# A tile's ranks behind the next step's scores, and VectorE's masks and sums ahead of a tile's places

## The chip, the cores and the metric

One Trainium2 chip, one of its cores. The time is device microseconds of one execution. TensorE is called PE in the profile's rows, VectorE DVE, ScalarE ACT, GpSimd POOL and SyncE SP.

## The reference

One decoder layer over 1024 tokens of width 1024, all in float32: sliding-window attention (16 query heads over 4 key heads, window 128, a sink per head), and behind it a mixture of 32 experts of which each token takes 4.

```
h = rmsnorm(x) * (1 + sc_m) + sh_m
scores = q . k + rel_bias, masked to the window, blocks of 128 queries against 256 keys
probs = softmax([scores, sink])[:-1];   m = (probs . v) @ w_o + b_o
x = x + g_m * m
h = rmsnorm(x) * (1 + sc_f) + sh_f
logits = h @ w_r + b_r;  top 4 of 32, gates = softmax of the four
every token is put into the lists of its four experts; each expert: clamped SwiGLU of x @ w_in, @ w_out
x = x + g_f * sum over the four of gate * expert(token);  out = rmsnorm(x)
```

## The kernel before, in words

The kernel has a stage for the queries, keys and values, an attention stage, a short stage that finishes the lists of the experts, and the stage of the 32 experts, whose weights stream in. The change lies in the attention stage.

The attention stage is a loop over steps `u` from 0 to STEPS - 1, written out once per engine (the `for u in range(STEPS)` loops at L779 for ScalarE, L1104 for VectorE and L1573 for TensorE). There are 32 units (UNITS): unit `u` is a tile of 128 queries (`u // 4`) with one key head (`u % 4`). The engines run their instructions in the order written and wait on counting semaphores.

For a unit, TensorE makes the scores (`scores_product`, L1439) into banks 0 and 1 of PSUM. VectorE adds the bias and takes maxima (`scores_in`, first instruction L996, then L1000 to L1005); `scores_product(u)` waits for that first add of `scores_in(u - 1)` (semaphore `s_sadd`), since the banks are reused. ScalarE takes the exponentials (`exps`, L723, L725), VectorE the denominators (`denominators`, L1020, L1021), ScalarE divides (`normalise`, L730), TensorE transposes (`probs_transpose`, L1482), VectorE masks the transposed probabilities (`probs_out`, L1014), TensorE multiplies by the values (`pv_product`, L1493).

When the four units of a tile are done, the tile passes through further pieces, which are hung into later steps by tables built from `o_start(t)` (16, 18, 20, 22, 24, 26, 29 and 33 for the eight tiles): the output projection (`o_product`, L1513, in parts of 512 or 256 columns, `o_at`), its gate and residual on VectorE (`o_gate` L1028, `residual` L1034), squares on ScalarE (L768), the reciprocal root on GpSimd, `norm2` (L1041, VectorE, at `o_start + 3`), two transposes (`xn2_transpose`, L1530, at + 4 and + 5), the router's logits (`logits`, L1546, at + 6), `choose` and `count` on VectorE (L1048 to L1070, at + 7; `choose` ends with the `mask` of the four experts, L1057), `ranks` on TensorE (L1553, L1555, in `rank_at` at + 7: two small products, one for tile 0, that wait for the mask), `places` on VectorE (L1084 to L1089, `place_at` at + 8, waits for the ranks), and `lists` on TensorE (L1562, at + 8, waits for the places) with `add_list` on VectorE (L1097 or L1099). `logits` of a tile also waits for the places of every tile whose ranks lie in an earlier step (semaphore `s_dest`), because logits and ranks share bank 3.

In the steps 19, 21 and 23 to 31 (`waits_late`) VectorE takes `probs_out(u)` and `denominators(u + 1)` in step `u` itself, and in the even ones of these from 24 on behind `places`. TensorE's `ranks` is the last thing of its step: the tiles 0 to 4 have theirs in the steps 23, 25, 27, 29 and 31, the tiles 5 to 7 in 33, 36 and 40.

Of the kernel before, what the change touches and what calls it, by code (L numbers as in the profile page):

```python
# [33 lines left out]
UNITS = TT * NKV  # L34
# [33 lines left out]
def program(nc, x, c, w_mod, vecs, w_qkv, w_o, sinks, rel_table, router_w, router_b,  # L68
# [9 lines left out]
    with ctx:  # L78
# [251 lines left out]
        def o_start(t):  # L330
            return max(2 * KT + 2 * t, 4 * (t + 1) + 1)
# [15 lines left out]
        rank_at = {o_start(t) + 7: t for t in range(TT)}  # L347
        place_at = {o_start(t) + 8: t for t in range(TT)}
# [12 lines left out]
        def choice_bank(t):  # L361
            return bank(0) if t == LAST else bank(3)
# [7 lines left out]
        def head_at(place):  # L370
            return 2 * (place % 2) + place // 2
# [504 lines left out]
        def _(dve):  # L876
            vc = [0]

            def link(ins):
                vc[0] += 1  # L880
                ins.then_inc(s_v, 1)
                dve.wait_ge(s_v, vc[0])
# [105 lines left out]
            def scores_in(u):  # L988
                b, g = u // NKV, u % NKV
                z = 0 if b else P  # L990
                dve.wait_ge(s_sc, u + 1)
                if u >= 2:
                    dve.wait_ge(s_ptr, u - 1)
                s = scores[:, u % 2, :, z:]
                src = bank(0, 2).rearrange("p (h n) -> p h n", h=GRP)[:, :, z:]
                dve.tensor_tensor(out=s, in0=src, in1=relT[:, g * GRP:(g + 1) * GRP, z:], op=ALU.add).then_inc(s_sadd, 1)  # L996
                dve.wait_ge(s_sadd, u + 1)
                wrapped = scores[:, u % 2, :, P:]
                if b:
                    link(dve.tensor_tensor(out=wrapped, in0=wrapped, in1=scores[:, u % 2, :, 0:P], op=ALU.max))  # L1000
                link(dve.tensor_reduce(out=mx[:, u % 2, :], in_=wrapped, axis=AX.X, op=ALU.max))

                link(dve.scalar_tensor_tensor(out=negm[:, u % 2, :], in0=mx[:, u % 2, :], scalar=-1.0,
                                              in1=nsink[:, g * GRP:(g + 1) * GRP], op0=ALU.mult, op1=ALU.min))
                dve.tensor_tensor(out=dsk[:, u % 2, :], in0=negm[:, u % 2, :], in1=nsink[:, g * GRP:(g + 1) * GRP],  # L1005
                                  op=ALU.subtract).then_inc(s_nm, 1)

            def probs_out(u):
                dve.wait_ge(s_ptr, u + 1)
                if u >= 2:  # L1010
                    dve.wait_ge(s_pv, u - 1)
                src = bank(4).rearrange("p (h n) -> p h n", h=GRP)
                for v in range(2 if u // NKV else 1):
                    last = dve.tensor_tensor(out=probsT[:, u % 2, v, :].rearrange("p (h n) -> p h n", h=GRP), in0=src,  # L1014
                                             in1=key_mask[:, v:v + 1, :].to_broadcast([P, GRP, P]), op=ALU.mult)
                last.then_inc(s_ptv, 1)

            def denominators(u):
                dve.wait_ge(s_exp, u + 1)
                link(dve.tensor_tensor(out=den[:, u % 2, :], in0=rs[:, u % 2, :], in1=es[:, u % 2, :], op=ALU.add))  # L1020
                dve.reciprocal(rec[:, u % 2, :], den[:, u % 2, :]).then_inc(s_rec, 1)  # L1021

            def o_gate(n):
                _, t, lo, hi = o_parts[n]
                dve.wait_ge(s_op, n + 1)
                if n:
                    dve.wait_ge(s_x1, n)
                dve.tensor_tensor(out=gated[:, 0:hi - lo], in0=o_bank(n)[:, 0:hi - lo], in1=gmB[:, lo:hi], op=ALU.mult).then_inc(s_gt, 1)  # L1028
# [51 lines left out]
            def places(t):  # L1080

                here = destf[:, t * TOPK:(t + 1) * TOPK]
                dve.wait_ge(s_rank, t + 1)
                link(dve.tensor_tensor(out=ohp[:, :, :], in0=onehot,  # L1084
                                       in1=choice_bank(t)[:, 0:E].rearrange("p (o e) -> p o e", o=1).to_broadcast([P, TOPK, E]),
                                       op=ALU.mult))
                link(dve.tensor_reduce(out=here, in_=ohp[:, :, :], axis=AX.X, op=ALU.add))
                for j in range(TOPK):
                    last = dve.tensor_scalar(at_place[:, j, :], place_row[:, :], here[:, j:j + 1], None, ALU.is_equal)  # L1089
                last.then_inc(s_dest, 1)  # L1090
# [13 lines left out]
            for u in range(STEPS):  # L1104
                if 1 <= u <= UNITS and u - 1 not in waits_late:
                    probs_out(u - 1)
                if u < UNITS and u - 1 not in waits_late:
                    denominators(u)
                if u + 1 < UNITS:
                    scores_in(u + 1)  # L1110
                if u - 1 in o_at:
                    o_gate(o_at[u - 1])
                    residual(o_at[u - 1])
                if u in place_at:
                    places(place_at[u])
                if u in waits_late:
                    probs_out(u)
                    if u + 1 < UNITS:
                        denominators(u + 1)
                if u in normed and normed[u] == LAST:  # L1120
                    link(dve.tensor_scalar(in_group, e_f[:, 0:4], float(E), p_e[:, 0:1], ALU.mult, ALU.add))
                    link(dve.tensor_scalar(in_group, in_group, p_f[:, 0:1], None, ALU.is_equal))
                    choose(choose_at[u])
                if u in normed:
                    norm2(normed[u])
                if u in place_at and place_at[u] == LAST - 1:
                    choose(LAST)
                if u in place_at and place_at[u] < LAST:
                    add_list(place_at[u])
                if u in choose_at:  # L1130
                    if choose_at[u] < LAST - 1:
                        choose(choose_at[u])
                    count(choose_at[u])
                if u in normed and normed[u] == LAST:
                    last_half()
# [228 lines left out]
        def _(pe):  # L1364
# [66 lines left out]
            def scores_product(u):  # L1431
                b, g = u // NKV, u % NKV
                if u >= 1:
                    pe.wait_ge(s_sadd, u)
                for place in range(GRP):
                    r = head_at(place)
                    part = slice(64 * (r % 2), 64 * (r % 2) + 64)
                    lo_c, lo_k = (0, (b - 1) * P) if b else (P, 0)
                    last = pe.matmul(bank(0, 2)[:, place * 256 + lo_c:place * 256 + 256],  # L1439
                                     qT[part, b // 4, 2 * g + r // 2, b % 4 * P:(b % 4 + 1) * P], kT[part, g, lo_k:(b + 1) * P],  # L1440
                                     start=True, stop=True)
                last.then_inc(s_sc, 1)
# [107 lines left out]
            def ranks(t):  # L1550

                pe.wait_ge(s_mask, t + 1)
                last = pe.matmul(choice_bank(t)[:, 0:E], tri[:, :], mask[:, t % 2, :], start=True, stop=(t == 0))  # L1553
                if t:
                    last = pe.matmul(choice_bank(t)[:, 0:E], ones[:, :], macc[:, t - 1, :], start=False, stop=True)  # L1555
                last.then_inc(s_rank, 1)
# [16 lines left out]
            for u in range(STEPS):  # L1573
                if u < UNITS:
                    probs_transpose(u)
                if 1 <= u <= UNITS:
                    pv_product(u - 1)
                if u + 2 < UNITS:
                    scores_product(u + 2)
                if u in q_late:  # L1580
                    q_product(*q_late[u])
                if u in o_at:
                    o_product(o_at[u])
                if u in x2_half:
                    xn2_transpose(*x2_half[u])
                    if x2_half[u] == (LAST, 0):
                        xn2_transpose(LAST, 1)
                        keep_busy(2)
                        logits(LAST)
                if u in logit_at:  # L1590
                    keep_busy(busy_logits.get(logit_at[u], 0))
                    logits(logit_at[u])
                if u in place_at and place_at[u] < TT - 1:
                    lists(place_at[u])
                if u in rank_at:
                    keep_busy(busy_ranks.get(rank_at[u], 0))
                    ranks(rank_at[u])

# [213 lines left out]
```

## Time and profile before

| | us |
|---|---|
| median of 3 runs | 1984.61 (1983.97 to 1985.31) |
| profiled execution, its own time | 1988.83 |
| its span, first to last instruction | 1987.4 |
| TensorE busy in the span | 1939.9 (98%) |
| VectorE busy | 655.9 (33%) |
| ScalarE busy | 468.1 (24%) |
| GpSimd busy | 218.0 (11%) |
| mean granted TensorE clock | 0.994 of full speed |

The page names each group by line, engine and tile. A busy time is the time in which the engine had an instruction running; the number in brackets behind an instruction of a timeline is the time in which the engine had nothing, and the instruction that ended it. A granted clock of 1.00 is 2.4 GHz and of 0.50 is 1.2 GHz.

### The profile page before, as it was taken

To read this page: it belongs to the slowest core of one execution; us is meant where nothing else is said; L and a number is where in the kernel's file an instruction comes from. 1 tells how busy PE (TensorE), PEld (TensorE's weight loads), DVE (VectorE), ACT (ScalarE), POOL (GpSimd) and SP (SyncE) were. 2 spreads that over 40 slices of the span, in tenths; PEclk is the share of its full clock that TensorE was granted. 3 is DMA by queue.
4 is the path that set the end of the run, shared out by engine and by line. 5 is a ranking of instruction groups with operands and counts; after the bars stand their busy time and mean duration, and the time that the engine had idled before them with its cause. 6 is when DMAs were issued, how large, how long until landed. Compare 5 with 4: busy or idle time off the path is not lost.

```text
span 1987.4 us, 50915 instructions
## 1 busy us (share of the span) xinstructions
PE 1939.9 (98%) x22971; PEld 1738.6 (87%) x22971; DVE 655.9 (33%) x1890; ACT 468.1 (24%) x1382; POOL 218.0 (11%) x250
## 2 busy tenths in 40 slices
PE   7999999998999999999999999999999999999997
PEld 4756765556999999999999999999999999999997
DVE  2654766665321222222222222222222222222224
ACT  2204644431111111111111112221211111112213
POOL 2003000001010101011111111101010101101002
PEclk8999999999999999999999999999999999999999
DMA  9781121116987888788878797979797988999985
GB/s 360 283 181 30 44 75 53 43 53 207 361 302 285 304 297 322 286 297 300 299 281 325 266 334 277 334 256 367 249 371 243 354 312 326 344 323 338 324 320 218
DMA packets 150207, 523.95 MB, mean 264 GB/s; under 512 B 10026, under 2 KB 15810, under 8 KB 149986
## 3 DMA queue, kind: packets, MB, share of 16 engines
q1 hardware_dynamic: 131186, 467.68, 65.4%
q0 software_dynamic: 17200, 52.59, 7.8%
q8 instruction: 183, 3.00, 0.6%
q10 hardware_dynamic: 1600, 0.36, 0.1%
q14 instruction: 38, 0.31, 0.1%
HBM read 485.34 MB, written 34.21 MB: 261 GB/s over the span
## 4 chain that ended last, share of the span: by engine, by line
PE 94%; DVE 2%; DMA 1%; issue 1%; SPq 1%; ACT 0%; POOL 0%; DVEq 0%; ACTq 0%; POOLq 0%
PE ps L1665 47%; PE ps L1699 23%; PE ps L1513 5%; PE ps L1461 4%; PE ps L1521 3%; PE ps L1653 2%; PE ps L1639 2%; PE ps L1439 2%; PE ps L1493 1%; PE ps L1457 1%; DMA ring<-in_w_mod 1%; PE ps L1482 1%; PE ps L1377 0%; SPq L413 0%; DMA U<-xn_d,U 0%
## 5 line engine op out<-in xcount | busy, mean ns | idle before, releaser
L1665 PE MATMUL ps<-U,ring 128*64 128x120 f32 (+11 forms) x13312 | 947.0, 270 | 11.7 <-issue 9.7
L1665 PEld LDWEIGHTS ps<-U,ring 128*64 128x64 f32 (+1 forms) x13312 | 927.0, 149 | 27.1 <-issue 25.4
L1699 PE MATMUL ps<-U,ring 128*64 128x120 f32 (+11 forms) x6656 | 468.5, 270 | 0.7 <-issue 0.6
L1699 PEld LDWEIGHTS ps<-U,ring 128*64 128x64 f32 (+1 forms) x6656 | 461.5, 149 | 4.5 <-issue 3.9
L1248 DVE TENSOR_SCALAR U<-ps,U 128x120 f32<-128x120 f32 (+11 forms) x256 | 90.8, 355 | 1110.5 <-PE ps L1665 1073.2
L824 ACT ACTIVATE U<-U 128x120 f32<-128x120 f32 (+11 forms) x256 | 80.2, 313 | 909.7 <-DVE U L1248 909.7
L835 ACT ACTIVATE U<-ps,U,modT 128x120 f32<-128x120 f32 (+11 forms) x256 | 118.9, 464 | 287.4 <-PE ps L1699 287.3
L588 POOL DMA_INDIRECT acc_d<-U x43 | 43.3, 1008 | 764.1 <-DVE U L1240 760.5
L1513 PE MATMUL ps<-ring 128*128 128x512 f32 (+1 forms) x288 | 114.9, 552 | 0.0
L1513 PEld LDWEIGHTS ps<-ring 128*128 128x128 f32 x288 | 53.4, 190 | 54.4 <-issue 52.9
L810 ACT ACTIVATE U<-ps,modT,Af 128x120 f32<-128x120 f32 (+11 forms) x252 | 91.9, 469 | 10.3 <-PE ps L1639 10.3
L1250 DVE TENSOR_SCALAR U<-ps,U 128x120 f32<-128x120 f32 (+11 forms) x256 | 88.5, 346 | 0.0
L1461 PE MATMUL ps<-ring 128*128 128x512 f32 x192 | 86.3, 603 | 0.0
L1257 DVE SCALAR_TENSOR_TENSOR U<-U 128x120 f32<-128x120 f32 (+11 forms) x256 | 76.8, 300 | 8.8
L570 POOL DMA_INDIRECT U<-xn_d,U x44 | 42.1, 956 | 342.4 <-PE ps L1639 312.6
L1461 PEld LDWEIGHTS ps<-ring 128*128 128x128 f32 x192 | 36.2, 193 | 42.3 <-issue 41.5
L1255 DVE TENSOR_TENSOR U<-U 128x120 f32<-128x120 f32 (+11 forms) x256 | 73.1, 285 | 0.0
L723 ACT ACTIVATE ring<-ring,negm 128x128 f32<-128x128 f32 x128 | 49.8, 391 | 53.8 <-DVE dsk L1005 53.8
L1240 DVE SCALAR_TENSOR_TENSOR U<-ps,U 128x512 f32<-128x512 f32 (+11 forms) x88 | 60.8, 742 | 2.5 <-PE ps L1653 1.4
L1521 PE MATMUL ps<-ring 128*128 128x256 f32 x256 | 59.5, 386 | 0.0
L582 POOL DMA_INDIRECT U<-acc_d,U x44 | 41.8, 949 | 153.5 <-DMA acc_d<-U 149.5
L1521 PEld LDWEIGHTS ps<-ring 128*128 128x128 f32 x256 | 47.3, 190 | 10.7 <-issue 4.6
(229 smaller groups left out, 1106.3 us busy)
## 6 DMA issues: line engine op xcount, KB each, us to landing
ring<-in_moe_w SPq DMA_DIRECT2D x191, 2048.0 KB, 9.9
U<-in_w_mod SPq DMA_DIRECT2D x8, 2048.0 KB, 11.9
ring<-in_w_mod SPq DMA_DIRECT2D x3, 2048.0 KB, 19.5
ring<-in_w_qkv SPq DMA_DIRECT2D x3, 2048.0 KB, 18.1
acc_d<-xr SPq DMA_DIRECT2D x10, 512.0 KB, 3.3
xr<-in_x SPq DMA_DIRECT2D x8, 512.0 KB, 9.2
ring<-in_w_o SPq DMA_DIRECT2D x2, 2048.0 KB, 8.3
xn_d<-U SPq DMA_DIRECT2D x8, 512.0 KB, 2.6
```

The costliest lines, as they stand in the source:

```text
L810: last = act.activation(xT[:, k, 0:n], bank(rows_bank(r, q))[:, at:at + n], ACT.Identity, scale=Af[:, k:k + 1], bias=modT[:, 24 + k:25 + k])
L824: act.activation(sbuf_[:, j % 2, 0:n], gbuf[:, j % 2, 0:n], ACT.Sigmoid, scale=1.702)\
L835: act.activation(yT[:, m, 0:n], bank(m % 4)[:, 0:n], ACT.Identity, scale=modT[:, 40 + m:41 + m], bias=biasT[:, 16 + m, r:r + 1]).then_inc( ...
L1248: dve.tensor_scalar(gbuf[:, j % 2, 0:n], bank(j % 4)[:, 0:n], biasT[:, j, r:r + 1], 7.0, ALU.add, ALU.min).then_inc(s_gr, 1)
L1250: dve.tensor_scalar(lbuf[j % 3][:, 0:n], bank(j % 4)[:, 256:256 + n], biasT[:, 8 + j, r:r + 1], -6.0, ALU.add, ALU.max).then_inc(s_je, 1)
L1255: link(dve.tensor_tensor(out=gsbuf[:, j % 2, 0:n], in0=gbuf[:, j % 2, 0:n], in1=sbuf_[:, j % 2, 0:n], op=ALU.mult))
L1257: dve.scalar_tensor_tensor(out=actT[:, j, 0:n], in0=lbuf[j % 3][:, 0:n], scalar=8.0, in1=gsbuf[:, j % 2, 0:n], op0=ALU.min, op1=ALU.mult). ...
L1461: last = pe.matmul(group_bank(n), w[:, k, m * P:(m + 1) * P], hT[:, k, h * 512:h * 512 + 512], start=(k == 0), stop=(k == KT - 1))
L1513: last = pe.matmul(o_bank(n)[:, 0:hi - lo], attnT[:, k, t * P:(t + 1) * P], wo[:, k, lo:hi], start=(k == 0), stop=(k == KT - 1))
L1521: last = pe.matmul(q_bank(2 * m + z)[:, 0:256], wq[:, k, m * P:(m + 1) * P], hT[:, k, 512 + z * 256:768 + z * 256], start=(k == 0), stop=( ...
L1665: last = pe.matmul(bank(j % 4)[lo:hi, s * 256:s * 256 + n], w[:, k, s, (j % 2) * P + lo:(j % 2) * P + hi], xT[:, k, 0:n], start=(k == 0), ...
L1699: last = pe.matmul(bank(m % 4)[lo:hi, 0:n], w[:, k, (m % 4) * P + lo:(m % 4) * P + hi], actT[:, k, 0:n], start=(k == 0), stop=(k == KT - 1))
```

## The change

TensorE: `ranks` of the tiles 0 to 4 moves out of the end of its step (23, 25, 27, 29, 31) into the next step (24, 26, 28, 30, 32), behind `probs_transpose`, `pv_product` and `scores_product` of that step and ahead of its `q_product` and `o_product`. In step 30 and 32 there is no `scores_product` ahead of it. The tiles 5 to 7 stay where they were.

VectorE: in the steps 24, 26, 28 and 30 `probs_out(u)` and `denominators(u + 1)` now stand ahead of `places` instead of behind it.

```
@@ vector @@
                 if u - 1 in o_at:
                     o_gate(o_at[u - 1])
                     residual(o_at[u - 1])
-                if u in place_at:
-                    places(place_at[u])
                 if u in waits_late:
                     probs_out(u)
                     if u + 1 < UNITS:
                         denominators(u + 1)
+                if u in place_at:
+                    places(place_at[u])
@@ tensor @@
                 if u + 2 < UNITS:
                     scores_product(u + 2)
+                if u - 1 in rank_at and u <= UNITS:
+                    ranks(rank_at[u - 1])
                 if u in q_late:
                     q_product(*q_late[u])
...
-                if u in rank_at:
+                if u in rank_at and u >= UNITS:
                     keep_busy(busy_ranks.get(rank_at[u], 0))
                     ranks(rank_at[u])
```

## Rows read from the trace of the kernel before

**Rows 1.** Stages: length, busy time of PE, PEld, DVE, ACT, POOL; clock; DMA
```profile
272.00:480.00 208.00, 196.53 (x1080) 108.92 (x1079) 132.03 (x362) 79.87 (x284) 9.75 (x20) 0.98 0.20 76
480.00:1900.00 1420.00, 1409.62 (x19298) 1385.16 (x19298) 345.12 (x1147) 269.97 (x723) 162.66 (x168) 1.00 0.86 310
```

**Rows 2.** Timeline of PE, steps 27 to 29: start, length, line, [idle before]
```profile
392.96 0.64 PE L1553 MATMUL ps<-ring,tri 128*128 128x32 f32 x2 [2.68 <-DVE ring L1057]
...
394.86 1.98 PE L1493 MATMUL ps<-ring,U 128*64 128x256 f32 x8
396.76 2.09 PE L1439 MATMUL ps<-U 64*128 64x256 f32 x8
398.78 3.90 PE L1513 MATMUL ps<-ring 128*128 128x256 f32 x16
...
403.04 1.12 PE L1546 MATMUL ps<-wr,U 128*64 128x32 f32 x32
...
404.56 0.66 PE L1482 MATMUL ps<-ident,ring 128*128 128x128 f32 x4
```

**Rows 3.** Timeline of PE, end of step 25 and step 26
```profile
371.20 0.31 PE L1553 MATMUL ps<-ring,tri 128*128 128x32 f32 x2
...
371.57 0.63 PE L1482 MATMUL ps<-ident,ring 128*128 128x128 f32 x4
372.13 1.08 PE L1493 MATMUL ps<-ring,U 128*64 128x256 f32 x8
373.15 1.14 PE L1439 MATMUL ps<-U 64*128 64x256 f32 x8
```

**Rows 4.** Timeline of ACT, steps 28 and 30
```profile
389.68 1.28 ACT L730 ACTIVATE ring<-ring,rec 128x128 f32<-128x128 f32 x4
...
398.27 0.19 ACT L725 ACTIVATE es<-dsk 128x4 f32<-128x4 f32 x1
...
419.47 0.19 ACT L725 ACTIVATE es<-dsk 128x4 f32<-128x4 f32 x1
```

**Rows 5.** Timeline of DVE, step 28
```profile
393.62 1.23 DVE L996 TENSOR_TENSOR ring<-ps,U 128x1024 f32<-128x1024 f32 x1 [0.17 <-DVE ring L1070]
...
397.41 0.28 DVE L1084 TENSOR_TENSOR ohp<-ring,ps 128x128 f32<-128x128 f32 x1
...
398.96 1.28 DVE L1014 TENSOR_TENSOR ring<-ps,ring 128x512 f32<-128x512 f32 x2
...
400.35 0.18 DVE L1021 RECIPROCAL rec<-den 128x4 f32<-128x4 f32 x1
```

**Rows 6.** Windows of 1 us around the fall and the return of the clock
```profile
392.00:393.00 1.00, 0.04 (x1) 0.04 (x1) 0.89 (x4) 0.62 (x2) 0.00 (x0) 0.67 0.84 340
...
399.00:400.00 1.00, 1.00 (x5) 0.90 (x6) 1.00 (x3) 0.00 (x0) 0.00 (x0) 0.92 0.00 0
```

**Rows 7.** Timeline of PE, steps 30 to 32
```profile
420.93 1.13 PE L1546 MATMUL ps<-wr,U 128*64 128x32 f32 x32
...
423.63 0.66 PE L1482 MATMUL ps<-ident,ring 128*128 128x128 f32 x4 [1.11 <-ACT ring L730]
...
429.22 0.31 PE L1553 MATMUL ps<-ring,tri 128*128 128x32 f32 x2
...
431.63 1.12 PE L1546 MATMUL ps<-wr,U 128*64 128x32 f32 x32 [0.87 <-DVE ring L1089]
```

**Rows 8.** Timeline of DVE, steps 30 and 32
```profile
419.14 0.28 DVE L1084 TENSOR_TENSOR ohp<-ring,ps 128x128 f32<-128x128 f32 x1
...
420.69 1.28 DVE L1014 TENSOR_TENSOR ring<-ps,ring 128x512 f32<-128x512 f32 x2
...
422.08 0.18 DVE L1021 RECIPROCAL rec<-den 128x4 f32<-128x4 f32 x1
...
430.48 1.01 DVE L1089 TENSOR_SCALAR ring<-place_row,destf 128x192 f32<-128x192 bf16 x4
```

**Rows 9.** Timeline of PE, the two long gaps ahead of the experts
```profile
475.81 1.97 PE L1639 MATMUL ps<-ident,U 128*128 128x128 f32 x16 [1.85 <-DMA U<-xn_d,U]
479.64 6.58 PE L1665 MATMUL ps<-U,ring 128*128 128x192 f32 x39 [1.86 <-DMA ring<-in_moe_w]
```

More of the change, by code:

```diff
@@ L1113, in _ @@
                     residual(o_at[u - 1])
-                if u in place_at:
-                    places(place_at[u])
                 if u in waits_late:
@@ L1119, in _ @@
                         denominators(u + 1)
+                if u in place_at:
+                    places(place_at[u])
                 if u in normed and normed[u] == LAST:
@@ L1579, in _ @@
                     scores_product(u + 2)
+                if u - 1 in rank_at and u <= UNITS:
+                    ranks(rank_at[u - 1])
                 if u in q_late:
@@ L1594, in _ @@
                     lists(place_at[u])
-                if u in rank_at:
+                if u in rank_at and u >= UNITS:
                     keep_busy(busy_ranks.get(rank_at[u], 0))
```

## The prediction

> **What bounds the kernel now.** I read the windows by stage first. From 480 to 1900 us TensorE is busy 1409.6 of 1420 us; the reader sees there that nothing before that stage can help it except by starting it sooner [rows 1]. In the stage of the change, 272 to 480 us, TensorE has 196.5 of 208 us, so about 11 us are idle, and the clock is 0.98 in the mean. All that follows is whether these gaps shrink, and whether what is gained at a step reaches the end. Next I read TensorE's timeline from step 23 to 32 for gaps at the edited places, and then VectorE's and ScalarE's for what ends them.
>
> Of the five moved `ranks`, one stalls. Tile 1's, typical of the unstalled ones, starts at 371.20 with no idle time and the transposes follow at 371.57 [rows 3]. Tile 2's waits 2.68 us, from 390.28 to 392.96, for the mask [rows 2]. Within that gap the clock falls: the window 392 to 393 has 0.67, so full speed until about 392.3, and 399 to 400 has 0.92, so half speed (1.2 GHz) until about 399.1 or 399.2 [rows 6]. Some 6.2 us of work ran at half speed: `pv_product` 1.98 us and the scores 2.09 [rows 2] against 1.08 and 1.14 two steps earlier [rows 3]. That is about 3.1 us lost on top of the gap. Two smaller gaps follow: 1.11 us in step 31 for `normalise(31)`, and 0.87 us in step 32 for `places(4)` [rows 7].
>
> **Tiles 0 and 1 (steps 24 and 26).** No wait goes. `ranks` costs TensorE 0.37 us (371.20 to 371.57) wherever it stands [rows 3]. `places` ends later by `probs_out` and the sums, 1.57 us (398.96 to 400.35 plus 0.18) [rows 5], but its readers stand behind a projection part of 512 columns. 0 us; without that projection it would be up to 1.57 us.
>
> **Tile 2 (steps 27, 28), the one wait that is removed.** TensorE reaches `probs_transpose(28)` at 390.28. It needs `normalise(28)`, which ends at 389.68 + 1.28 = 390.96 [rows 4]. So 0.7 us of waiting stays. Transposes 0.56 and `pv_product` 1.02 (differences of starts in rows 3) bring TensorE to 392.6. Now `scores_product(30)` waits for the first add of `scores_in(29)`. In VectorE's unchanged order that add stands behind tile 2's choice and count, and ends at 393.62 + 1.22 = 394.85 [rows 5]. This is what is late next: a new wait of 2.3 us, and scores at 394.9 instead of 396.76. With 1.1 us for the scores and 0.37 for the ranks, the projection of step 28 starts at 396.35 at full clock, against 398.78.
>
> It matters what the gain is made of. At full clock the old order, leaving its wait at 392.96, needs 0.37 + 0.56 + 1.02 us and reaches the same scores at 394.91. The wait is only exchanged; the whole gain would be clock. Against that, the new order has the ranks behind the scores: 0.37 us on the path. Further, `places(2)` moves from 397.41 by 1.57 us; the sums don't wait longer, as the exponentials end at 398.46 [rows 4] and the mask work at about 398.6. It ends at about 400.55. TensorE is ready for `logits(3)` at 396.35 plus 4.1 (403.04 - 398.78 less 0.15 of slow clock) = 400.45 and gets the places at 400.7. From there 1.52 us to the next step (403.04 to 404.56) [rows 2]: step 29 starts at 402.2 instead of 404.56, 2.35 us sooner, if the clock does not fall.
>
> Does it? The old gap was 2.68 us in one piece, and the clock fell 2.05 us into it. The new ones are 0.7 and 2.3 us with 1.6 us of work between. Two gaps of 1.85 and 1.86 us, with 1.97 us of work between, had no fall [rows 9]. 2.3 us lies nearer to the first. If it falls, it does so about when the scores start, and all of the some 6.6 us at half speed are work: 3.3 us lost, of which the 0.25 us of waiting for places are cover. Step 29 then starts at about 405.3, 0.7 us later than before. The two ends are -2.35 and +0.7 us.
>
> The Trainium skill ("TensorE: Matmul & The Clock Gate", section "What's actually happening") says that the slow clock is the default which activity releases, and that the chip watches on a free-running beat, so that the same kernel meets it differently from run to run. One trace of before cannot show that. By that rule neither the fall before nor its absence after is a fixed property, and a median over runs would hold a mixture of the cases below.
>
> **Tile 3 (steps 29, 30).** `ranks(3)` was not stalled. `places(3)` was at 419.14 to 420.69, and `logits(4)` followed at 420.93 without idle time [rows 7, 8]. Behind `probs_out(30)` and the sums (1.57 us; the exponentials are done by 419.66 [rows 4]) it ends at 422.26; with the same 0.24 us, `logits(4)` is at 422.5. Logits and lists take 1.52 us: step 31 starts at 424.0. Before it started at 423.63, because it waited for `normalise(31)`, whose reciprocal was at 422.08. That one now is at 420.5 and its wait of 1.11 us is gone, but the wait for places in front costs more: +0.4 us.
>
> **Tile 4 (steps 31, 32).** `ranks(4)` started at 429.22, places ended at 430.48 + 1.01 = 431.49, and `logits(5)` followed at 431.63 after 0.87 us idle [rows 7, 8]. Now ranks stand behind `pv_product(31)`: 429.22 + 0.4 + 1.02 + 0.37 = 431.0. Places take about 1.65 us (until 431.49 from about 429.85), so 432.7, and logits 432.85: 1.2 us later than before, the 0.4 included. There is no scores product in this step that could profit. From there to the experts the chain runs without slack; I carry the 1.2 us through in full. If waiting for data in front of the experts [rows 9] covered it, it would be 0; I do not take that, as those transfers start off the same chain.
>
> **Sum.** With the same clock in both: (+0.7, or +0.6 where it falls in neither) + 1.2 = +1.9 us. Against the profiled execution, 1988.83 us (span 1987.4, 1.4 us around it), this gives 1990.7. The median of the runs is 4.2 us below that execution; the same +1.9 on 1984.61 gives 1986.5.
>
> **The rivals.**
> 1. The fall of the clock is avoided: -2.35 + 1.2 = -1.15 us, 1983.5. For it: the one long gap is split, and its pieces are shorter. Against it: 3.0 us idle of 4.6 us remain.
> 2. A fall that was not there: if the ordinary run before has none (the profiled one is 4.2 us above the median, and a fall costs 3.1), and the 2.3 us gap brings one, the price is 3.3 + 0.6 + 1.2 = about +5 us, 1989.6. It decides from a gap somewhere between 1.86 and 2.7 us. The gaps of 1.6 and 1.7 us now ahead of `logits(4)` and `logits(5)` lie just below.
> 3. A clear gain: the whole stall with its slow clock goes, 2.68 + 3.1 = 5.8 us, 1978.8. It would need the scores' wait for VectorE not to hold; the add at 394.85 speaks against it.
> 4. It does nothing: the shifts are covered ahead of the experts, 1984.6.
>
> **How the numbers follow.** Same clock in both, +1.9: 0.48. Rival 1: 0.26. Rival 2: 0.12. Rival 3: 0.04. Rival 4: 0.10. The range reaches from below rival 1 to rival 2, with some 1 us for the runs' own spread (1.3 us between three): 1982.5 to 1989.7. 0.2% is 4.0 us, about what a measurement can tell from no change. Below 1980.6 lies rival 3 and little else: 0.05. Above 1988.6 lies most of rival 2: 0.11. The rest, 0.84, is no change.
>
> **What would show it.** In the new trace: TensorE idle about 0.7 us before the transposes of step 28 on L730, and 2.3 us before L1439 on L996; if the latter gap is absent, my main step is wrong. No gap on L1553 of tile 2. Whether a window behind 394 us has a clock under 1. Waits on L1089 ahead of L1546 of about 1.6 us near 421 and 1.7 us near 431, and none on L730 in step 31. The stage of the experts should have the same length to a few tenths; if it changes by more, the difference is not from these edits.

## The result

| | before | changed |
|---|---|---|
| median | 1986.53 us (34 runs, 1981.66 to 1993.51) | 1989.95 us (33 runs, 1986.68 to 1997.66) |
| ratio | | 1.0019, interval 1.0012 to 1.0027 |
| profiled execution | 1988.83 us | 1994.36 us |
| its span | 1987.4 us | 1992.8 us |

The change makes the kernel slower, by 2.4 to 5.4 us, about 3.8. Forecast were +1.9 us and a time of 1986.5; 1989.95 lies just outside of the range that ended at 1989.7. The median of before is itself 1.9 us above that of the three runs which the prediction started from; the remaining 1.5 us of the miss in the absolute time are the prediction's own.

TensorE's timeline of the changed kernel, steps 27 to 32, and one place among the experts (start, length, line, in brackets the idle time before and what ended it). It answers to [rows 2, 3, 7]:

```profile
382.99 0.66 PE L1482 MATMUL ps<-ident,ring 128*128 128x128 f32 x4
...
390.76 0.66 PE L1482 MATMUL ps<-ident,ring 128*128 128x128 f32 x4 [0.74 <-ACT ring L730]
391.35 1.08 PE L1493 MATMUL ps<-ring,U 128*64 128x256 f32 x8
394.65 1.44 PE L1439 MATMUL ps<-U 64*128 64x256 f32 x8 [2.22 <-DVE ring L996]
396.02 0.63 PE L1553 MATMUL ps<-ring,tri 128*128 128x32 f32 x2
396.46 0.61 PE L1555 MATMUL ps<-ring,ones 128*128 128x32 f32 x2
396.89 6.31 PE L1513 MATMUL ps<-ring 128*128 128x256 f32 x16
...
405.09 0.66 PE L1482 MATMUL ps<-ident,ring 128*128 128x128 f32 x4
...
422.91 1.13 PE L1546 MATMUL ps<-wr,U 128*64 128x32 f32 x32 [1.39 <-DVE ring L1089]
...
433.60 1.12 PE L1546 MATMUL ps<-wr,U 128*64 128x32 f32 x32 [1.84 <-DVE ring L1089]
...
775.40 1.12 PE L1701 MATMUL ps<-U,ring 128*64 128x88 f32 x22 [2.04 <-issue]
```

The wait of 2.68 us on L1057 ahead of tile 2's ranks is gone. In its place stand 0.74 us for ScalarE's L730 and 2.22 us for VectorE's add L996, 2.96 us in all. The gap of 1.11 us ahead of step 31's transposes has become 1.39 us ahead of step 30's logits, and the 0.87 us ahead of step 32's logits have become 1.84.

The new wait is followed by half speed, as the windows of 1 us show, which answer to [rows 6]; the last one is the experts' stage, to hold against [rows 1] (the column after the five engines' busy times is the granted clock: 1.00 is 2.4 GHz, 0.50 is 1.2 GHz):

```profile
394.00:395.00 1.00, 0.35 (x4) 0.34 (x6) 0.97 (x2) 0.00 (x0) 0.00 (x0) 1.00 0.02 8
395.00:396.00 1.00, 1.00 (x8) 0.37 (x4) 0.96 (x2) 0.00 (x0) 0.00 (x0) 0.68 0.00 0
396.00:397.00 1.00, 1.00 (x7) 0.98 (x5) 0.90 (x5) 0.53 (x3) 0.00 (x0) 0.50 0.00 0
...
402.00:403.00 1.00, 1.00 (x5) 0.80 (x5) 0.00 (x0) 0.00 (x0) 0.00 (x0) 0.91 0.00 0
...
480.00:1900.00 1420.00, 1405.91 (x19199) 1380.82 (x19199) 343.23 (x1142) 270.60 (x724) 163.29 (x168) 1.00 0.86 309
```

The fall comes at 395.4 (0.68 in its window), 0.7 us behind the end of the long gap, and lasts to 402.2 (0.91), 6.8 us. The projection, L1513 x16, takes 6.31 us where [rows 2] have 3.90.

The experts' first product starts at 481.86 us, against 479.64 before [rows 9]: 2.2 of the 5.4 us between the two spans. The other 3.2 us are lost in the experts' stage: from 480 to 1900 us TensorE is busy 1405.9 us of the 1420 instead of 1409.6, and about 1.0 us of that difference is the gap just ahead of the first product at 481.86. The longest gap in it is the one of 2.04 us at 775.40, which the trace ascribes to nothing ("issue").

### The profile page after: what moved, and what is told of

Same layout as the page of the kernel before. It is cut to its first block, busy times and chain, and to the rows that moved or that the text cites. A ratio compares the mean times of both kernels' runs of the same rounds, so it can differ in the third digit from the quotient of the medians.

```text
span 1992.8 us, 50915 instructions
## 1 busy us (share of the span) xinstructions
PE 1943.1 (98%) x22971; PEld 1741.4 (87%) x22971; DVE 655.9 (33%) x1890; ACT 468.2 (23%) x1382; POOL 219.1 (11%) x250
## 4 chain that ended last, share of the span: by engine, by line
PE 94%; DVE 2%; DMA 1%; issue 1%; SPq 1%; ACT 0%; POOL 0%; ACTq 0%; DVEq 0%; POOLq 0%
PE ps L1667 47%; PE ps L1701 23%; PE ps L1513 5%; PE ps L1461 4%; PE ps L1521 3%; PE ps L1655 2%; PE ps L1641 2%; PE ps L1439 2%; PE ps L1493 1%; PE ps L1457 1%; DMA ring<-in_w_mod 1%; PE ps L1482 1%; PE ps L1377 0%; SPq L413 0%; DMA U<-xn_d,U 0%
## 5 line engine op out<-in xcount | busy, mean ns | idle before, releaser
L1513 PE MATMUL ps<-ring 128*128 128x512 f32 (+1 forms) x288 | 117.3, 562 | 0.0
L1513 PEld LDWEIGHTS ps<-ring 128*128 128x128 f32 x288 | 55.1, 197 | 53.4 <-issue 51.2
```

The costliest lines, as they stand in the source:

```text
L1513: last = pe.matmul(o_bank(n)[:, 0:hi - lo], attnT[:, k, t * P:(t + 1) * P], wo[:, k, lo:hi], start=(k == 0), stop=(k == KT - 1))
```

## The experiments

The stretch from the transposes of step 27 to those of step 29 holds all that tile 2's move does. I read it from each trace's L1482 (the line moves by two in the three kernels that move the denominators), together with how long the clock was at 1.2 GHz after the gap. "Logits" is the time from step 29's transposes to step 32's logits, which holds tile 3 and 4. The last column is the time from step 27's transposes to the experts' first product.

| trace | order at tile 2 | at half speed | 27 to 29 | logits | to experts |
|---|---|---|---|---|---|
| before | old | 6.8 us | 21.32 | 27.07 | 96.40 |
| dve_only | old | 3.4 us | 20.03 | 27.35 | 94.85 |
| den_first | old | 3.4 us | 20.03 | 25.90 | 92.72 |
| ranks0_only | old | 3.4 us | 20.03 | 27.07 | 93.87 |
| before_fill | old, filled | none | 18.66 | 26.86 | 93.29 |
| fill_den | old, filled | none | 18.44 | 25.90 | 90.81 |
| fill_den_again | old, filled | none | 18.45 | 25.88 | 92.94 |
| changed | new | 6.8 us | 22.10 | 28.51 | 98.87 |
| after_again | new | 6.8 us | 22.10 | 28.51 | 98.73 |
| pe_only | new | 6.8 us | 22.10 | 28.23 | 98.20 |
| tile4_back | new | 6.8 us | 22.10 | 27.34 | 96.43 |
| ranks2_only | new | none | 18.78 | 27.09 | 93.56 |
| after_fill | new, filled | none | 18.94 | 28.51 | 97.49 |

Two things to know for the table. Half speed at other places isn't in its third column: in seven of the 13 traces (before_fill, fill_den_again, changed, after_again, pe_only, ranks2_only, after_fill) the clock also fell around the transposes ahead of the experts' first product, and that product then started 4.3 to 4.7 us after the first of these transposes instead of 3.4 to 3.8, which is in the last column. And each kernel has one trace, two for the changed kernel and for the fastest version, so that the lengths of the falls are a small sample.

Each ratio below is to the kernel before, run in the same session (its medians are 1986.49, 1986.63 and 1985.43 us in the three sessions: the first for the next four kernels, the second for the four after them, the third for ranks0_only, ranks2_only and fill_den_again).

**The changed kernel again (after_again).**

> The changed kernel once more, as the one that the three beside it are measured against. Theory A (order): the attention stage ends some 2.2 us later than before in its trace (TensorE starts the experts' first product at 481.9 instead of 479.6), and that is all that the edit does; the rest of the 5.4 us between the two profiled spans is the experts' stage, which varies from execution to execution. Then this run's time stands about 2 us over the kernel before. Theory B (clock): the edit also makes falls of TensorE's clock more frequent, 3 us each, so that the time stands 3 to 5 us above and the runs with a granted clock of 0.992 to 0.994 are slower by 3 to 4 us than those with 0.995 to 0.997. Theory C: the experts' stage itself is longer behind the edit; then its length (first experts' product to last) is again about 3 us over that of before.

1989.11 us, ratio 1.0014 (1.0003 to 1.0025): slower again. The two stretches of the attention stage in the table are those of the first changed trace, 22.10 and 28.51 us. The span after the experts' first product was 1509.3 us, against 1510.9 in the first changed trace and 1507.8 in before. The granted clock of the single runs gives the verdict on theory B. Of 95 runs of before (three sessions), 44 had a mean of 0.997 or more and 13 of 0.994 or less, on average 0.9960. Of 47 of the changed kernel 3 and 15, on average 0.9947. Within each kernel a run loses 1.2 to 1.4 us per 0.001 of clock (slopes of -1.19 to -1.43 over the runs of before and of the changed kernel). So the missing 0.0013 is worth an estimated 1.6 to 1.8 us, half of the loss. It is a rough estimate: the average clock of before itself differs between the three sessions, from 0.9957 to 0.9964. The rest fits the waits that the order costs, so that A and B both seem to hold, and neither alone. Theory C expected the stage behind the experts' first product to be about 3 us longer than in before; here it is 1.5 us longer, which neither shows nor refutes it (more on it under "The experts' stage" below).

**Only TensorE's part (pe_only).**

```
 vector: places, then probs_out and denominators (as before)
 tensor: ranks of tiles 0 to 4 behind the next step's scores (as changed)
```

> Only the TensorE part: ranks of tiles 0 to 4 in the next step, VectorE's places stay ahead of the masks and sums. Theory A: no wait of 1.4 us ahead of the logits of step 30 (back to a wait for the normalised probabilities of 1.1 us in step 31), the scores of step 28 still wait about 2.2 us, and the logits of step 32 come about 0.9 us later than before. 0.4 us faster than the full change, about 1.5 us slower than before. Theory B: the fall of the clock at step 28 is as frequent as in the full change, so that 3 us or more stand over before.

1991.22 us, ratio 1.0023 (1.0012 to 1.0034). By the ratio that is 4.6 us, above theory A's 1.5 us and within what B allowed. Theory A's other forecast, 0.4 us faster than the full change, was missed: the median is 2.1 us above after_again's, though the two intervals overlap. Waits as expected: 2.22 us on L996 with a fall of 6.8 us, 1.11 us ahead of step 31, 1.83 us ahead of step 32's logits. TensorE's part alone is enough for the whole loss.

**Only VectorE's part (dve_only).**

```
 vector: probs_out and denominators, then places (as changed)
 tensor: ranks at the end of their steps (as before)
```

> Only the VectorE part: probs_out and denominators ahead of places, ranks stay at the end of their steps. Theory A: the wait of 2.7 us for the mask ahead of ranks in step 27 stays, the places wait ahead of step 30's logits is about 1.4 us and the one of step 31 is gone, +0.4 us at step 31; the ranks of tile 4 are not late, so about +0.5 us over before in all. Theory B: as the gap of step 27 is that of before, the frequency of falls is that of before, and the time is within 1 us of it.

1985.28 us, ratio 0.9995 (0.9986 to 1.0004): no difference. The logits' stretch is 0.28 us longer than in before, near the 0.4 expected. This trace also shows what the one of before could not: the same gap, 2.68 us, with half speed for only 3.4 us (the wait, then windows of 1 us):

```profile
388.78 0.41 PE L1553 MATMUL ps<-ring,tri 128*128 128x32 f32 x2 [2.68 <-DVE ring L1057]
```

```profile
388.00:389.00 1.00, 0.22 (x2) 0.22 (x2) 0.86 (x5) 0.44 (x2) 0.00 (x0) 1.00 1.02 418
389.00:390.00 1.00, 1.00 (x8) 0.88 (x7) 0.83 (x2) 0.00 (x0) 0.00 (x0) 0.67 0.33 123
390.00:391.00 1.00, 1.00 (x6) 0.53 (x6) 0.97 (x2) 0.00 (x0) 0.00 (x0) 0.50 0.02 8
...
392.00:393.00 1.00, 1.00 (x8) 0.78 (x8) 0.90 (x5) 0.45 (x3) 0.00 (x0) 0.62 0.00 0
393.00:394.00 1.00, 1.00 (x8) 0.63 (x5) 1.00 (x3) 1.00 (x6) 0.00 (x0) 1.00 0.00 0
```

Full speed is back at 392.8 us, before the projection at 393.48 begins.

**Tile 4's ranks back (tile4_back).**

```
-                if u - 1 in rank_at and u <= UNITS:
+                if u - 1 in rank_at and u < UNITS:
-                if u in rank_at and u >= UNITS:
+                if u in rank_at and u >= UNITS - 1:
```

> The full change, but the ranks of tile 4 stay at the end of step 31. Theory A: the places of tile 4 start 1.1 us sooner and so do the logits of step 32 (wait 0.7 to 0.9 us instead of 1.8); 1.1 us faster than the full change, about 1 us over before. Theory B: the gap of 1.84 us in step 32 is one of those in which the clock falls in some executions; then more than 1.1 us is gained in the median.

1988.09 us, ratio 1.0005 (0.9992 to 1.0019). The wait ahead of step 32's logits is 0.87 us again, and the stretch is 1.17 us shorter than in the changed kernel. The median is 1.0 us below after_again. Theory A's 1.1 us fit, but the intervals of the two ratios overlap, so only the trace shows this price.

**Two products in the gap of step 28 (after_fill).**

```
+            def fill_gap(u, count):
+                pe.wait_ge(s_gt, o_at[u] - 1)
+                for _ in range(count):
+                    pe.matmul(o_bank(o_at[u]), ident[:, :], U[:, 8192:8704], start=True, stop=True)
...
+                if u == 28:
+                    fill_gap(u, 2)
                 if u + 2 < UNITS:
                     scores_product(u + 2)
```

> The full change, and in step 28, in the gap of 2.2 us ahead of the scores that wait for VectorE, TensorE gets two products of 128x512 without a reader (0.43 us per pass, two passes each, 1.7 us) into the bank that its next projection overwrites. The order of all other work stays. Theory A (order alone): the gap is covered, but the time stays where the full change has it, 2 to 3 us over before, as the extra work only fills idle time. Theory B (the clock is the larger part): the fall of the clock in step 28, 6.8 us long in three of three traces of this order, is gone; step 29 starts about 3 us sooner (at 402.0 instead of 405.1, from a common start), the mean granted clock rises by about 0.0017, and the time is within 1 us of before. The fall ahead of the experts' first transposes, if it comes again, costs the experts' start nothing or little, since that waits for weights in any case.

1986.58 us, ratio 0.9998 (0.9986 to 1.001): as fast as before, and 2.5 us under after_again of the session before it. The mean granted clock over its 12 runs is 0.9959, against 0.9947 for the changed kernel. TensorE's timeline of step 28:

```profile
388.23 0.65 PE L1482 MATMUL ps<-ident,ring 128*128 128x128 f32 x4 [0.74 <-ACT ring L730]
388.82 1.08 PE L1493 MATMUL ps<-ring,U 128*64 128x256 f32 x8
389.83 1.98 PE L1573 MATMUL ps<-U,ident 128*128 128x512 f32 x4
392.13 1.14 PE L1439 MATMUL ps<-U 64*128 64x256 f32 x8 [0.31 <-DVE ring L996]
...
393.67 3.70 PE L1513 MATMUL ps<-ring 128*128 128x256 f32 x16
```

The scores start as late as the add of L996 lets them, nothing useful is done sooner, and yet everything behind them is at full speed: step 29 comes after 18.94 us instead of 22.10. That is what theory B said of an edit which adds work only. One trace without a fall would not be enough, as ranks2_only below has none either without any added work; but the four traces with the two products have no fall at this place, and eight of the nine without them have one. Half speed did come elsewhere in this trace. It began at 428.8, 0.9 us behind the end of the gap of 1.84 us ahead of step 32's logits (window of 1 us):

```profile
429.00:430.00 1.00, 1.00 (x12) 0.34 (x10) 0.00 (x0) 0.00 (x0) 0.00 (x0) 0.50 0.81 208
```

So the longer gap which the change makes there can cost a fall too: it did in one of the four traces that have it. In the traces with the shorter gap (0.87 us) there was none.

**The same two products in before's gap (before_fill).**

```
+                if u == 27:
+                    fill_gap(u + 1, 2)
                 if u in rank_at:
```

> The kernel before with the same two products in its gap of 2.7 us ahead of tile 2's ranks, at the end of step 27. Theory B: no fall in step 28; the scores of step 28 start at 394.9 as the adds allow, and the projection at 396.0 instead of 398.8. 1.5 to 3 us faster than before, by how often and for how long the clock falls there in the ordinary execution (3.4 us in one trace, 6.8 in another). Theory A: no change against before.

1984.21 us, ratio 0.9989 (0.9976 to 1.0002): by the medians 2.4 us faster, but the interval just reaches no change. In the trace the fall in step 28 is gone, and 27 to 29 takes 18.66 us against 20.03 and 21.32. Of the wait for the mask 0.97 us is left:

```profile
387.76 1.88 PE L1573 MATMUL ps<-U,ident 128*128 128x512 f32 x4
390.61 0.41 PE L1553 MATMUL ps<-ring,tri 128*128 128x32 f32 x2 [0.97 <-DVE ring L1057]
```

The clock fell once more at 469.2 us, for 3.4 us, around a gap of 0.81 us ahead of the experts' transposes.

**Denominators ahead of the masks (den_first).**

```
                 if u in waits_late:
+                    if u in place_at and u + 1 < UNITS:
+                        denominators(u + 1)
                     probs_out(u)
-                    if u + 1 < UNITS:
+                    if u not in place_at and u + 1 < UNITS:
                         denominators(u + 1)
```

> The kernel before, with only the denominators moved between places and probs_out in the steps 24, 26, 28 and 30. Should the wait of 1.1 us for the normalised probabilities in step 31 be the only real cost of VectorE's old order, it goes without the price that the full change pays ahead of the logits of step 30: TensorE's transposes of step 31 follow lists without a gap, 1.1 us faster than before. If the time of a step here is set by something else, the gap turns up on L1014 or L1089 and nothing is gained.

1985.35 us, ratio 0.9991 (0.9979 to 1.0003): 1.3 us by the medians, again not clear by itself. The trace has step 32's logits 25.90 us after step 29's transposes, 1.17 us less than before, and no gap on L730. This keeps places where they were and gets the one thing that VectorE's part of the change was good for.

**Both (fill_den), and once more (fill_den_again).**

> The two products in the gap of step 27 and the denominators between places and probs_out, both on the kernel before. If both gains hold and add up: 2.6 to 4 us faster than before, 6 us or more under the full change.

> The version with two products in the gap of step 27 and the denominators ahead of the masks, once more on another occasion, to see whether its gain holds: 3 to 5 us faster than before. Its trace has no fall of the clock in step 28 and no gap ahead of the transposes of step 31.

1982.5 us, ratio 0.9979 (0.9967 to 0.9991), and 1981.82 us, ratio 0.9979 (0.9967 to 0.9992): 4.1 and 3.6 us by the medians below before, the fastest version, and faster than both kernels. The ratios agree on two occasions. As expected, neither trace has a fall in step 28. That does not make the whole stage safe: the second trace has 10.2 us at half speed from 470.2 us on, ahead of the experts and into their first products. The window of fill_den from 380 to 480 us has the clock at 1.00, and step 31's transposes (L1484 here) follow lists without a gap:

```profile
380.00:480.00 100.00, 93.03 (x616) 60.50 (x613) 64.83 (x218) 33.23 (x105) 7.98 (x13) 1.00 0.32 112
```

```profile
413.85 1.13 PE L1548 MATMUL ps<-wr,U 128*64 128x32 f32 x32
414.90 0.53 PE L1564 MATMUL ps<-ring 128*32 128x192 f32 x8
415.37 0.66 PE L1484 MATMUL ps<-ident,ring 128*128 128x128 f32 x4
```

**Tile 0's ranks alone (ranks0_only), and tile 2's alone (ranks2_only).**

```
+                if u - 1 in rank_at and rank_at[u - 1] == 0:      (== 2 in the other)
+                    ranks(0)
-                if u in rank_at:
+                if u in rank_at and rank_at[u] != 0:
```

> The kernel before, with only tile 0's ranks moved behind the scores of step 24. No wait goes and none comes, so the attention stage is that of before in both theories. What it tells apart is the experts' stage (first experts' product to the end of the span), which took 1508.9 to 1510.9 us in five traces with all or nearly all ranks moved, and 1506.8 to 1508.5 in five with the order of before on TensorE. Theory D (the experts' stage is only unsteady): this trace lies anywhere between, and the time is within 1 us of before. Theory E (any moved instruction on TensorE shifts what streams in beside the experts, whatever the waits): about 1509.5 again, and 1 to 2 us slower than before.

1985.59 us, ratio 0.9991 (0.9979 to 1.0002): theory E, that a moved instruction makes the kernel 1 to 2 us slower whatever the waits, is not borne out by the time, whose interval ends at 0.4 us slower. Yet this trace had the longest experts' stage of all, 1511.8 us. It has a gap of 2.52 us that ends at 765.45, the longest among the experts in any trace, and 3.4 us at half speed begin 0.3 us behind it:

```profile
765.00:766.00 1.00, 0.56 (x11) 0.56 (x13) 0.00 (x0) 0.00 (x0) 0.00 (x0) 0.86 0.95 320
766.00:767.00 1.00, 1.00 (x16) 0.96 (x12) 0.00 (x0) 0.00 (x0) 0.00 (x0) 0.50 1.00 393
```

One profiled execution's experts' stage is thus no measure of what an edit costs in the ordinary runs.

> The kernel before, with only tile 2's ranks moved, behind the scores of step 28. The wait of 2.7 us for the mask is gone; 0.7 us for the normalised probabilities and 2.2 us for VectorE's add take its place, and the clock falls for 6.8 us as in all four traces of that order so far. From the transposes of step 27 to those of step 29: 22.1 us, against 21.3 (fall of 6.8 us) and 20.0 (fall of 3.4 us, two traces) in the order of before. So 0.8 to 2.1 us slower than before, and none of the two later prices (ahead of the logits of the steps 30 and 32). If the fall is rarer here, the difference goes below 1 us.

1987.23 us, ratio 1.0008 (0.9998 to 1.0019): by the ratio 1.6 us slower, inside of what was expected, but the interval still holds no change. Against the expectation, its profiled execution had no fall in step 28:

```profile
386.76 0.66 PE L1482 MATMUL ps<-ident,ring 128*128 128x128 f32 x4 [0.74 <-ACT ring L730]
387.35 1.08 PE L1493 MATMUL ps<-ring,U 128*64 128x256 f32 x8
390.65 1.14 PE L1439 MATMUL ps<-U 64*128 64x256 f32 x8 [2.22 <-DVE ring L996]
...
392.19 3.70 PE L1513 MATMUL ps<-ring 128*128 128x256 f32 x16
```

The same gaps to 0.01 us as in the changed kernel, and full speed. So the fall behind them is likely (four of five traces), not certain.

## Why the prediction was right or wrong

**What is late next: right.** The prediction said 0.7 us on L730 and 2.3 us on L996 in place of the 2.7; the trace has 0.74 and 2.22. This was the step that decides the sign. The scores of step 28 cannot start before VectorE's add, in either order of TensorE, so removing the wait for the mask could bring nothing but clock. The two traces at full clock in step 28 show it: the scores come 11.76 us behind the transposes of step 27 in fill_den and 11.67 in after_fill.

**Tile 0 and 1: right.** No gap came or went; ranks0_only is the same speed as before.

**Tile 2 at an equal fall: right.** +0.7 us was forecast for a fall of 6.8 us in both, 22.10 - 21.32 = 0.78 was measured. Without a fall +0.6 was forecast; 18.94 - 18.66 = 0.28 (both filled) and 18.78 - 18.66 = 0.12 came out. The 0.37 us of the ranks on the path are there (13.21 us from the transposes of step 27 to the projection of step 28 in after_fill, 12.84 in before_fill). What the sum left out is that the old order at full clock waits some 0.2 us ahead of step 29's transposes, which fill_den with its earlier denominators does not (18.44). The waiting for places in that sum, put at 0.25 us, is about 0.15 in after_fill.

**Tile 3 and 4: right in kind, a little low.** +1.2 us was forecast, 28.51 - 27.07 = 1.44 measured. VectorE's part was put at +0.4 and has 0.28 (dve_only). TensorE's was left with 0.8 and has 1.16 (pe_only), tile 4 alone 1.17 (tile4_back). The term that was too small is the ranks themselves: the sum took 0.37 us, the time until TensorE starts its next product, where VectorE's `places` waits for their result. The changed kernel has 0.67 us from their start to the first instruction that reads them:

```profile
431.13 0.41 PE L1553 MATMUL ps<-ring,tri 128*128 128x32 f32 x2
...
431.80 0.29 DVE L1084 TENSOR_TENSOR ohp<-ring,ps 128x128 f32<-128x128 f32 x1 [1.07 <-PE ps L1555]
```

**The case chosen for the clock: the step that failed.** The sum took "the same clock in both", with before's fall as its one trace had it, 6.8 us. Half speed behind the old gap lasted 6.8 us in one trace and 3.4 in three; behind the new one 6.8 us in four and none in one. Mean of the step 27 to 29 stretch: 20.35 us over the four, 21.44 over the five, so that the term is about +1.1 us and not +0.7 as far as nine traces can say, and +2.07 for the commonest pair (22.10 against 20.03). The commonest pair and the late steps give 2.07 + 1.44 = 3.5 us; the means give 2.5. The two ratios of the changed kernel are worth 3.8 and 2.8 us. An edit points the same way: with the fall in step 28 filled away, the changed kernel is as fast as before (after_fill). Rival 2 had this mechanism, at 0.12, and only as a fall against none. Rival 1, that a split gap would be spared the fall, was given 0.26 and is refuted as the ordinary case: the 3.0 us idle in 4.6 that spoke against it weighed more than the shorter pieces that spoke for it. The argument from [rows 9], gaps of 1.85 us without a fall, was too kind as well: in the changed trace itself the clock fell right behind the first of the two, there only 1.29 us long (the window from 476 to 478 us has 0.82), and in after_fill behind one of 1.84. Over all 13 traces the length of this one gap ahead of the experts' transposes does not tell where the clock falls: it fell around gaps of 0.81, 0.92, 1.09, 1.22, 1.29, 1.60 and 1.68 us, and not at 0.71, 0.79, 0.87, 0.99, 1.40 and 1.85.

The Trainium skill ("TensorE: Matmul & The Clock Gate", section "What's actually happening") was cited for a fall that differs from run to run. The traces agree: the same 2.68 us gap gave 3.4 and 6.8 us at half speed, the same 2.22 us gap gave 6.8 and none. The consequence for the working was drawn only halfway: if one trace cannot fix the length, the forecast should not have carried that one trace's length for before.

**The baseline.** 1.9 us of the miss in the absolute time is the median of 3 runs, 1984.61, against 1986.53 over 34. The range added 1 us for the runs' spread where single runs of before lie from 1981.7 to 1993.5. This matters as much as the clock: the upper end stood 5.1 us above the starting median, and 1989.95 is 3.4 us above the median of 34 runs.

**The experts' stage: open.** The prediction asked that its length stay the same to a few tenths. From the experts' first product to the end it was 1506.8 to 1509.9 us in the six traces with TensorE's old order (the longest is fill_den_again's, with half speed into its first products), and 1508.9 to 1511.8 in the seven with some ranks moved. TensorE's idle time in it (its length less the busy time) is 22.1 to 23.6 us in the six and 23.7 to 25.3 in the seven, 1.6 us apart in the mean. So the traces differ, and those of ranks0_only and after_fill do as well. Against its being a cost in the ordinary runs stands that neither of these two kernels is measurably slower than before; the interval of ranks0_only allows 0.4 us, that of after_fill 2.0. The gaps stand under "issue" and were not traced to a cause. Whether part of the changed kernel's loss lies there was not settled.

## What to carry to other kernels

When an in-order engine no longer waits for one result of another engine, look for the next thing it needs of that same engine: here the mask was followed, on VectorE, by the very add that the scores need, and both orders reached the scores at the same time, to 0.1 us. What a gap on TensorE cost here was its length plus half of the time at 1.2 GHz behind it, and in step 28 that second part could be removed without touching the order, with products nobody reads. And when VectorE's small result (the denominators) feeds a longer chain than the large one beside it, move the small one alone: moving both past the places gave back at the logits what it had won.

## What the runs showed of the hardware

Splitting a TensorE gap of 2.68 us into 0.74 and 2.22 us with 1.6 us of work between did not keep the clock at 2.4 GHz; 6.8 us at 1.2 GHz followed in four of five traces, where the single gap had 3.4 us in three of four and 6.8 in one. Two products of 128x512, about 1.9 us of unread work (1.88 us for the four instructions in before_fill, 1.98 in after_fill), kept it up in step 28 in all four traces that had them; three of these four have a fall further on, ahead of the experts. The mean granted clock of a run, though rounded to 0.001, goes with its time: 1.2 to 1.4 us per 0.001 in the runs of these two kernels.
